# Constant matmuls in TensorE's waits of the router chain of a two-layer decoder trunk

## What was changed

`keep_warm(b, n)` issues n float16 matmuls of a constant 128x128 matrix by 256 columns of ones into bank b. Nothing reads the results. In each layer 24 stand behind the transposes of the first token tile, 18 behind the router's logits, and 4 behind the rank sums. They wait for nothing and signal nothing; TensorE runs its instructions in order.

```diff
+                def keep_warm(b, n):
+
+                    for _ in range(n):
+                        pe.matmul(bank[:, b, 0:256], before16[:, :], ones16[:, :].unsqueeze(1).to_broadcast([P, 2, P]),
+                                  start=True, stop=True)
+
                 pe.wait_ge(act_done, A("gt7"))
                 x1_transposed(0, 0)
                 x1_transposed(0, 1)
+                keep_warm(3, 24)
                 x1_transposed(1, 0)
...
                 ended("logits", pe.matmul(bank[:, 6, E:2 * E], part_sb[:, 1, :], const("fold"), start=True, stop=True))
+                keep_warm(0, 18)
                 pe.wait_ge(dve_done, D("sel", 1))
...
                 ended("rank", mm)
+                keep_warm(0, 4)
```

## The computation

```python
for i in range(DEPTH):                         # DEPTH = 2
    ...                                        # projections, two attention branches, merge
    x = layer_norm(DN_ALPHA * x + mix, ln1_g[i], ln1_b[i])
    y_moe = grouped_moe(x, w_router, b_router, w_e_gate[i], w_e_up[i], w_e_down[i])
    x = layer_norm(DN_ALPHA * x + y_moe, ln2_g[i], ln2_b[i])

def grouped_moe(x, w_router, b_router, w_gate, w_up, w_down):
    logits = jnp.einsum('bsd,de->bse', x, w_router) + b_router
    probs = jax.nn.softmax(logits, axis=-1)
    # best of 4 groups by the sum of its top 2, then the top 2 experts in it
    ...
    for e in range(N_EXPERTS):                 # 16, D_FF = 1024
        h = jax.nn.silu(x @ w_gate[e]) * (x @ w_up[e])
        y = y + combine[..., e:e + 1] * (h @ w_down[e])
```

## Baseline

| | |
|---|---|
| time, median of 3 runs | 1624.96 us (1624.31 to 1625.05) |
| profiled execution: time, span | 1623.71 us, 1621.9 us |
| mean granted TensorE clock | 0.979 |
| TensorE (PE) busy | 1480.3 us, 91% |
| VectorE (DVE) busy | 551.9 us, 34% |
| ScalarE (ACT) busy | 515.6 us, 32% |
| DMA | 512.52 MB, mean 316 GB/s |
| chain that ended last | PE 69%, DMA 19%, DVE 4%, issue 4%, ACT 3% |

### One profiled run, no edit

One profiled execution on the slowest core, in us unless ns is written; L12 is line 12 of the kernel. 1 busy time (PEld: TensorE's weight loads), 2 busy tenths in 40 slices (PEclk: granted clock), 3 DMA queues, 4 the chain that ended last, 5 costly groups with the idle time before them and its releaser, 6 DMA issues.

```text
span 1621.9 us, 22749 instructions
## 1 busy us (share of the span) xinstructions
PE 1480.3 (91%) x9186; PEld 820.4 (51%) x9186; DVE 551.9 (34%) x714; ACT 515.6 (32%) x608; POOL 2.3 (0%) x7
## 2 busy tenths in 40 slices
PE   5999999979999989889779999999799999898895
PEld 4678678844334423323266785887443343333331
DVE  5639655651110111011165486456401110110102
ACT  6558767430001000000074586774300001000000
POOL 0000000000000000000000000000000000000000
PEclk9999999989999999999979999999899999999998
DMA  9635642887999999999937156348699999999994
GB/s 305 216 105 181 224 144 96 324 308 324 427 428 427 426 428 428 429 426 427 405 117 260 67 203 222 133 163 321 222 414 427 428 425 428 428 428 427 428 428 193
DMA packets 88048, 512.52 MB, mean 316 GB/s; under 512 B 13136, under 2 KB 13264, under 8 KB 63104
## 3 DMA queue, kind: packets, MB, share of 16 engines
q1 hardware_dynamic: 87360, 508.88, 77.8%
q10 hardware_dynamic: 576, 2.10, 0.3%
HBM read 509.92 MB, written 1.05 MB: 315 GB/s over the span
## 4 chain that ended last, share of the span: by engine, by line
PE 69%; DMA 19%; DVE 4%; issue 4%; ACT 3%; SPq 1%; DVEq 0%; ACTq 0%
PE bank L915 28%; PE bank L623 18%; DMA ring<-in_w_e_gate 10%; PE bank L639 9%; DMA area<-in_w_e_gate 5%; DMA ring<-in_w_e_down 4%; PE bank L902 3%; PE bank L594 3%; PE bank L876 3%; PE bank L790 2%; PE bank L819 1%; DVE ring L441 1%; PE bank L721 1%; ACT ring L994 0%; DMA ring<-in_w_in 0%
## 5 line engine op out<-in xcount | busy, mean ns | idle before, releaser
L915 PE MATMUL bank<-ring,area 128*64 128x512 f32 x1952 | 434.4, 597 | 38.6 <-DMA ring<-in_w_e_down 16.9
L623 PE MATMUL bank<-xT,ring 128*128 128x256 f16 x2688 | 304.4, 275 | 10.0 <-ACT xacc L1088 3.1
L915 PEld LDWEIGHTS bank<-ring,area 128*64 128x64 f32 x1952 | 137.7, 137 | 312.4 <-issue 256.2
L623 PEld LDWEIGHTS bank<-xT,ring 128*128 128x128 f16 x2688 | 261.7, 99 | 52.0 <-issue 5.1
L441 DVE SCALAR_TENSOR_TENSOR ring<-ring 128x4096 f16<-128x4096 f32 x48 | 212.3, 4423 | 86.0 <-ACT ring L994 85.8
L994 ACT ACTIVATE ring<-ring 128x4096 f16<-128x4096 f32 x48 | 173.4, 3613 | 24.2 <-PE bank L623 20.4
L1614 DVE TENSOR_TENSOR area<-bank,area 128x512 f32<-128x512 f32 x32 | 22.1, 692 | 464.6 <-PE bank L915 464.6
L915 PE MATMUL bank<-area 128*64 128x512 f32 x736 | 165.2, 595 | 15.0 <-DMA area<-in_w_e_down 5.0
L1600 DVE TENSOR_TENSOR x_nat<-x_nat,bank 128x512 f32<-128x512 f32 x64 | 41.4, 683 | 263.3 <-PE bank L902 263.3
L915 PEld LDWEIGHTS bank<-area 128*64 128x64 f32 x736 | 52.3, 137 | 118.3 <-issue 96.2
L1171 ACT ACTIVATE area<-bank 128x512 f32<-128x512 f32 x32 | 19.1, 597 | 272.2 <-PE bank L594 272.2
(11 more groups left out here) (181 smaller groups left out, 986.3 us busy)
## 6 DMA issues: line engine op xcount, KB each, us to landing
ring<-in_w_e_down SPq DMA_DIRECT2D x42, 2048.0 KB, 32.5
ring<-in_w_e_gate SPq DMA_DIRECT2D x40, 2048.0 KB, 33.2
ring<-in_w_e_up SPq DMA_DIRECT2D x40, 2048.0 KB, 32.2
ring<-in_w_in SPq DMA_DIRECT2D x38, 2048.0 KB, 7.9
area<-in_w_e_gate SPq DMA_DIRECT2D x18, 2048.0 KB, 31.4
area<-in_w_e_up SPq DMA_DIRECT2D x14, 2048.0 KB, 24.9
area<-in_w_e_down SPq DMA_DIRECT2D x14, 2048.0 KB, 36.5
spare<-in_w_e_up SPq DMA_DIRECT2D x10, 2048.0 KB, 38.0
```

Of the source, the lines that this page charges most:

```text
L623: mm = pe.matmul(bank[:, b, half * TOK:(half + 1) * TOK], w[:, wi, k, col:col + P], rhs[:, k, xi, :], start=(k == 0 and n == 0), stop=(k = ...
L915: mm = pe.matmul(bank[n * SLOTS:(n + 1) * SLOTS, b, :], lhs(k), weights(c, kk)[:, n * 512:(n + 1) * 512], start=(k == 0), stop=(k == KT - 1))
```

## Timing with the edit

Change in run time: -0.41%.

| | before | with the change |
|---|---|---|
| time, median | 1624.61 us | 1618.02 us |
| ratio | | 0.9959, 95% interval 0.9946 to 0.9972 |
| span of the profiled execution | 1621.9 us | 1616.6 us |
| mean granted clock | 0.979 | 0.986 |
| PE busy | 1480.3 us | 1482.9 us |

Both medians are of 6 runs taken side by side. The kernel with the change is 6.59 us faster, although TensorE (PE) is busy for 2.6 us more.

What follows compares the result with a forecast made beforehand. The prediction took the router chain alternating between VectorE and TensorE, up to the first gather, as the bound. Gather 2.1 us plus small products 1.1 us made 3.2 us a layer, 6.4 us in two: 1618.6 us, range 1616.4 to 1622.0.

Steps and rivals of the forecast that it cites:

- a chain in which VectorE and TensorE take turns: Around the router: normalisation, transposes, router products, top-k, rank sums, first gather; TensorE idles 3.20 and 3.00 us while VectorE works.
- The fills fit: In the waits of the router chain: 24 matmuls take about 2.7 us, 18 take 2.0, both inside their gaps at full clock.
- The gather: First gather behind the router: at full clock it falls from 5.97 to 3.84 us, giving 2.1 us a layer.
- The small products: Small TensorE products in the router chain: about a third of 3.22 us low-clock busy time comes off, about 1.1 us a layer.
- It lasts to the end: Behind the gather: DMA engines wait for TensorE to release places, so the weight stream starts and ends earlier by the same amount.
- The predicted sum: Over both layers' router stretches: 3.2 us a layer from gather and small products, 6.4 us in two layers.
- The way in which it might have ended slower: In the 3.00 us gap: clock not held, the 18 take about 4.1 us, adding 1.1 us a layer: 1627.2 us; slower 0.04.

## Afterwards

### Why the prediction was right

**The main cause.** The change made the kernel 6.59 us faster (1624.61 to 1618.02 us) because the constant matmuls keep TensorE's clock at its full level through the router chain. The stretch from the chain's first transposes to the first expert matmuls went from 20.09 to 16.84 us in layer 1 and from 20.08 to 16.85 us in layer 2. Before, the granted clock stood at 0.50 to 0.52 from 350 to 362 us, the level of 1.2 GHz; with the change it is 1.00 in every window there, and in layer 2 as well. That it is their work and not the presence of the instructions is shown by a run with the same number of matmuls in the same places but 16 columns each: the clock fell as before (0.50 from 350 to 362 us) and the time was 1624.26 us, against 1624.23 us without the change.

**Which path bounds it.** The prediction put the time on a chain in which VectorE and TensorE take turns, ending in the first gather of tokens. The trace after has the same waits, each still ended by VectorE. VectorE is busy for 551.8 us, 551.9 before, so the gain comes from what TensorE does between.

**The fills fit.** The prediction gave them 2.7, 2.0 and 0.45 us, from 113 ns a matmul. They took 2.78, 2.12 and 0.60 us, and 0.58, 1.02 and 0.77 us of idleness were left behind them, so none delayed a step.

**The gather** was to fall from 5.97 to 3.84 us, the time of a later one. It fell to 3.84 us in both layers. From the start of the gather to the first expert matmuls this gave 2.12 us in layer 1 and 2.06 us in layer 2, two thirds of the gain.

**The small products** were to give 1.1 us a layer, an estimate from 3.22 us of busy time at the low clock. In layer 1 the starts moved by 0.91 us up to the logits and 0.21 us up to the rank sums, 1.12 us; in layer 2 by 0.95 and 0.21 us, 1.16 us. The mechanism was right: the router products of the second token tile fell from 1.08 to 0.65 us, and the copies between them stayed. That a third of the busy time would come off the chain was read from no row, so that the term came out to a tenth is partly luck.

**It lasts to the end.** The prediction argued from the DMA engines, idle behind the gather until TensorE frees a place, that the weight stream would just start earlier. The first transfer behind the gather of layer 1 was issued 27.34 us after the first transposes and is now issued 24.09 us after them, 3.25 us earlier. From the experts of layer 1 to the transposes of layer 2 it was 782.11 us and is 782.21 us, from the experts of layer 2 to the end 454.49 and 454.48 us. Nothing was given back. The predicted sum was 6.4 us; the two stretches give 6.48 us and the medians 6.59 us (their interval is 4.5 to 8.8 us, from the ratios 0.9972 and 0.9946).

**What missed.** The way in which it might have ended slower was mispriced. It said that, if the clock is low, the 18 take about 4.1 us in a 3.0 us gap, cost 1.1 us a layer and gain nothing: 1627.2 us. With the 24 left out that start came about, and the 18 took 4.00 and 3.70 us. But the way from the logits to the rank sums grew by 0.64 and 0.37 us only, and the clock came back at about the start of the gather, 0.25 us into it in layer 1 and 1.5 us ahead of it in layer 2. The gather took 3.94 and 3.84 us. That kernel was 0.24% faster than before (ratio 0.9976), not slower. A fill that comes at the low clock and overruns its gap can still pay, when a longer piece of work follows.

**No fill does it alone.** With the 24 alone the stretch shrank by 0.53 and 0.40 us, with the 18 and 4 alone by 1.48 and 2.15 us, with all by 3.25 and 3.23 us: more than the two parts together in both layers. The 24 alone gain at the router products and the logits and lose some of it at the gather, which took 6.54 and 6.68 us, longer than the 5.97 and 5.91 us without any fill. The last 4 are not needed: without them the stretch is 16.85 us and the gather 3.84 us.

**The two levels.** The Trainium skill, "TensorE: Matmul & The Clock Gate", section "What's actually happening", says that the engine's clock has two states, half and full rate, that the throttled one is the default, and that activity releases it. The traces agree: windows inside a phase show 0.50 or 1.00, values between stand only where a window holds a change of level, and in the run without the 24 the clock of layer 2 rose while the constants ran (0.50 from 1157 to 1158 us, 0.75 in the next one).

### What to carry to other kernels

Where a heavy TensorE step stands at the end of a chain of short steps on other engines, look at the granted clock of that step and compare its duration with the same instructions elsewhere in the trace (here 5.97 against 3.84 us); the difference is what matmuls by constants in the waits can give back. Size the fill by the measured time of one such matmul at full clock so that it ends inside the wait, fill every long wait up to the heavy step, and leave out those that a run shows to be idle weight, as the last 4 here. No run here had fewer than 24 and 18 of full width, so how small a fill would still do is open. Then see whether what comes behind waits for TensorE, as the weight stream does here, since only then does the gain reach the end.

### What the hardware showed that was not expected

- With the 24 alone the clock fell at about 353.8 us in layer 1, just as TensorE finished the logits, and in layer 2 about 0.2 us behind them. The longest idle time in the 4 us before was 0.78 us, and TensorE had been busy for 1.41 of the 2 us from 350 to 352 and 1.36 of the next 2. So a long idle time ahead of it is not needed for a fall. Nor did so little work make one every time: where the 18 follow the logits, the clock held in both layers, though TensorE was busy for only 2.54 of the 4 us from 350 to 354 (all three fills) and for 1.00 of the 2 us from 350 to 352 (without the last 4). These runs do not show what decides it.
- The idle time just ahead of a step does not tell its clock. The gather began behind 1.20 us of idleness at 0.50 in the kernel before, and behind 1.22 us at 1.00 without the last 4.
- With the 24 alone the clock stayed low for longer: the gather began at 358.36 us and the clock was at 0.50 up to 364 us, 5.6 us of steady work. In the kernel before it was back in the window from 363 to 364 us (0.59 there, 1.00 behind it), about 4.5 us after the gather began at 359.33 us. The time that the clock takes to return was not the same, and a gather of 32 equal instructions cost 5.91 to 6.68 us depending on it.
- The stretch repeated in all four places where it was at the full level throughout: 16.84 to 16.85 us. Where the clock changed inside the chain it sometimes repeated (20.09 and 20.08 us before the change) and sometimes not (18.61 and 17.93 us with the 18 and 4 alone).
